# Fourier transforms and gate products of the first block placed between other products, memory value products issued later, selection ranks at other steps

**Profiler page.** How to read it: one execution, slowest core, us unless ns; L and a number is a source line. 1 busy time by engine, 2 the same in 40 slices (tenths; PEclk the granted TensorE clock), 3 DMA queues, 4 the chain that set the end, 5 groups by cost and what they waited for, 6 DMA issues and landing times.

```text
span 3473.8 us, 31418 instructions
## 1 busy us (share of the span) xinstructions
PE 3348.2 (96%) x12282; PEld 1769.3 (51%) x12282; DVE 1724.7 (50%) x3118; ACT 988.2 (28%) x2063; POOL 200.3 (6%) x203
## 2 busy tenths in 40 slices
PE   7999999999999999999999999999999999999997
PEld 3466555565456444543565655664444444444443
DVE  2166192143266361551465674744346656555556
ACT  4354111101354011122477777331211000000001
POOL 0000000020000000200000000000110011201120
PEclk9999999999999999999999999999999999999999
DMA  5100121130000101111101102211001101111012
GB/s 215 60 1 13 59 91 64 50 117 28 29 13 13 35 27 55 43 34 49 40 22 37 38 24 85 73 49 49 25 25 37 49 31 55 37 43 55 30 43 73
DMA packets 53073, 166.28 MB, mean 48 GB/s; under 512 B 5648, under 2 KB 10256, under 8 KB 52253
## 3 DMA queue, kind: packets, MB, share of 16 engines
q1 hardware_dynamic: 48058, 148.37, 12.2%
q10 hardware_dynamic: 4868, 15.91, 1.3%
HBM read 160.01 MB, written 11.32 MB: 49 GB/s over the span
## 4 chain that ended last, share of the span: by engine, by line
PE 87%; DVE 7%; ACT 3%; issue 1%; SPq 1%; DMA 1%; POOL 1%; DVEq 0%; ACTq 0%; POOLq 0%
PE ps L616 25%; PE ps L649 15%; PE ps L1338 14%; PE ps L1099 6%; PE ps L777 4%; PE ps L1111 3%; PE ps L800 2%; PE ps L789 2%; PE ps L981 2%; PE ps L1178 1%; PE ps L1189 1%; PE ps L1123 1%; PE ps L1083 1%; PE ps L1206 1%; PE ps L754 1%
## 5 line engine op out<-in xcount | busy, mean ns | idle before, releaser
L616 PE MATMUL ps<-sb 128*128 128x512 f32 (+1 forms) x2320 | 916.1, 554 | 13.2 <-ACT sb L1677 6.7
L1397 ACT ACTIVATE sb<-ps 128x512 f32<-128x512 f32 (+10 forms) x713 | 359.0, 518 | 1526.9 <-PE ps L616 432.1
L616 PEld LDWEIGHTS ps<-sb 128*128 128x128 f32 x2320 | 442.3, 192 | 479.8 <-issue 455.1
L649 PE MATMUL ps<-sb 128*128 128x512 f32 x1232 | 532.3, 593 | 3.5 <-ACT sb L1397 1.9
L1338 PE MATMUL ps<-sb 128*128 128x512 f32 x1232 | 532.1, 594 | 3.7 <-DVE sb L2775 3.7
L1338 PEld LDWEIGHTS ps<-sb 128*128 128x128 f32 x1232 | 234.5, 191 | 300.3 <-issue 293.2
L649 PEld LDWEIGHTS ps<-sb 128*128 128x128 f32 x1232 | 233.4, 190 | 298.3 <-issue 289.9
L1099 PE MATMUL ps<-sb 128*128 128x512 f32 x512 | 232.0, 599 | 2.5 <-DMA sb<-in_w_in 2.5
L2282 DVE SCALAR_TENSOR_TENSOR sb<-sb 128x1310 f32<-128x1310 f32 (+1 forms) x120 | 161.7, 1427 | 0.0
L1877 ACT ACTIVATE sb<-sb 128x384 int8<-128x384 f32 (+2 forms) x160 | 152.3, 953 | 20.9 <-DVE sb L2590 14.6
L777 PE MATMUL ps<-sb 96*128 96x512 f32 (+1 forms) x400 | 154.7, 521 | 1.6 <-DVE sb L2118 1.6
(11 more groups left out here) (274 smaller groups left out, 3409.1 us busy)
## 6 DMA issues: line engine op xcount, KB each, us to landing
sb<-in_w_in SPq DMA_DIRECT2D x77, 512.0 KB, 3.3
sb<-in_w_ada SPq DMA_DIRECT2D x48, 512.0 KB, 4.4
sb<-in_w_up SPq DMA_DIRECT2D x44, 512.0 KB, 3.4
sb<-in_w_down SPq DMA_DIRECT2D x40, 256.0 KB, 2.8
sb<-in_w_out SPq DMA_DIRECT2D x16, 512.0 KB, 3.5
sb<-in_w_mkv SPq DMA_DIRECT2D x16, 512.0 KB, 3.3
rows_dram<-vec_dram ACTq DMA_DIRECT2D x1, 6906.0 KB
sb<-rows_dram ACTq DMA_DIRECT2D x6, 1024.0 KB, 5.1
```

Source lines behind the costliest of these rows:

```text
L616: ins = mm(ps[:, 0:tn], w[:, k, :], src(k, t0, tn), start=(k == 0), stop=(k == nk - 1))
L649: ins = mm(ps[:, 0:512], stationary(k), moving(k), start=(first and k == 0), stop=(k == h - 1), skip_group_check=not first)
L1397: return act(out, in_, func, scale=scale)
```

**Starting point.**

| what | value |
|---|---|
| median of 3 runs | 3476.09 us |
| the profiled execution's own time | 3475.59 us |
| its span in the trace | 3473.8 us |
| TensorE (PE) matmul busy | 3348.2 us, 96% |
| VectorE (DVE) busy | 1724.7 us, 50% |
| ScalarE (ACT) busy | 988.2 us, 28% |
| GpSimd (POOL) busy | 200.3 us, 6% |
| chain that ended last | PE 87%, DVE 7%, ACT 3% |

**Reference program.**

```python
def reference(...):
    x = first_block(...)      # two layers of _layer, then an RMS norm
    return second_block(x, ...)

def _layer(x, xc, c, c_ctx, p, cos, sin, need_ctx_out):
    ...
    hp = h @ p["w_in"]
    ...
    attn = _block_attention(q, k_all, v_all)
    x = x + gate[:, None, :] * _branches(hp, attn, p)
    ...

def _conv_module(a, p):
    glu = a[..., :CONV_W] * jax.nn.sigmoid(a[..., CONV_W:])
    y = lax.conv_general_dilated(
        glu, p["conv_w"][:, None, :].astype(glu.dtype), window_strides=(1,),
        padding=[(CONV_K // 2, CONV_K // 2)], dimension_numbers=("NWC", "WIO", "NWC"),
        feature_group_count=CONV_W)
    y = y + p["conv_b"]
    y = jax.nn.silu(_layernorm(y, p["conv_ln_g"], p["conv_ln_b"]))
    return y @ p["w_pw"] + p["b_pw"]

def _fourier(f, p):
    b, n, _ = f.shape
    fg = f.astype(jnp.float32).reshape(b, n, FOURIER_GROUPS, FOURIER_GDIM)
    mixed = jnp.fft.fft2(fg, axes=(1, 3), norm="ortho").real.reshape(b, n, FOURIER_W).astype(f.dtype)
    return mixed @ p["w_fourier"] + p["b_fourier"]

def _spatial_gating(uv, p):
    u, v = uv[..., :SGU_W], uv[..., SGU_W:]
    v = _layernorm(v, p["sgu_ln_g"], p["sgu_ln_b"])
    b, n, _ = v.shape
    vc = v.reshape(b, n // CHUNK, CHUNK, SGU_GROUPS, SGU_GDIM)
    mixed = jnp.einsum("gij,bnjgc->bnigc", p["w_s"], vc) + p["b_s"].T[None, None, :, :, None]
    return u * mixed.reshape(b, n, SGU_W)

def _branches(hp, attn, p):
    conv = _conv_module(hp[..., CONV_OFF:FOUR_OFF], p)
    four = _fourier(hp[..., FOUR_OFF:SGU_OFF], p)
    sgu = _spatial_gating(hp[..., SGU_OFF:GATE_OFF], p)
    y = jnp.concatenate([attn, conv, four, sgu], axis=-1) * jax.nn.silu(hp[..., GATE_OFF:])
    return y @ p["w_out"]

def second_block(...):
    h = rmsnorm(x, norm_mix[l])
    x = x + hybrid_mixer(h, ...)          # three attentions, one of them dsa_attention
    h = rmsnorm(x, norm_mem[l])
    x = x + memory_attention(h, rmsnorm(mem, norm_memkv[l]), ...)
    h = rmsnorm(x, norm_ffn[l])
    x = x + conv_ffn(h, ...)
    return rmsnorm(x, norm_final)

# the selection, in dsa_attention:
def dsa_attention(q, k, v, iq, ik, iw, table):
    ...
    score = jnp.einsum('bqhk,bqh->bqk', jax.nn.relu(logits), iwb)
    score = jnp.where(kpos[None, None, :] <= qpos[None, :, None], score, NEG)
    _, idx = lax.top_k(score, topk)
    ...

def memory_attention(h, mem_n, w_mq, w_mkv, w_mo):
    Bn, S, D = h.shape
    q = (h @ w_mq).reshape(Bn, S, MEM_HEADS, MEM_HEAD_DIM)
    k, v = jnp.split(mem_n @ w_mkv, 2, axis=-1)
    k = k.reshape(Bn, -1, MEM_HEADS, MEM_HEAD_DIM)
    v = v.reshape(Bn, -1, MEM_HEADS, MEM_HEAD_DIM)
    s = jnp.einsum('bqhd,bkhd->bhqk', q, k).astype(jnp.float32) * (MEM_HEAD_DIM ** -0.5)
    p = jax.nn.softmax(s, axis=-1)
    o = jnp.einsum('bhqk,bkhd->bqhd', p, v.astype(jnp.float32)).astype(h.dtype).reshape(Bn, S, D)
    return o @ w_mo
```

**Patch.** In the first block, the Fourier features are computed chunk by chunk between the sums of the convolution's normalisation, and ScalarE copies them between its squares and roots. The pointwise products of the convolution move behind the transform. The mixing products of the gate's first chunk go in behind the seventh `sv` tile, those of the second chunk (first layer) behind the last tile, and those of the last chunk behind the first output product; VectorE and GpSimd add the bias and gate in the same order, the last bias now ahead of the first weight sums. The second weight tile of a pair is taken after that. In the memory attention, the first half of a head's value products is issued one unit later and the second half two units later, and ScalarE copies them later too. The ranks of query tiles 5 and 6 go from steps 40 and 51 to 48 and 50, and from step 54 on two pieces instead of three are ranked in a step.

```diff
@@ selection
-RANKED_AT = {34: 2, 36: 3, 38: 4, 40: 5, 51: 6, 54: 7}
+RANKED_AT = {34: 2, 36: 3, 38: 4, 48: 5, 50: 6, 54: 7}
...
-            rank_pieces(n, 2)
+            rank_pieces(n, 1 if n >= 54 else 2)
@@ TensorE: first product of a pair in the output projection
-        def seven_first(st, p):
+        def seven_first(st, p, then=None):
...
+            w = sevens[st, p] = [tile(0)]
             a = psum.take(e, (st, "a", p), (st, "c11", p))
             seven_product(st, p, "p1", a, True, lambda k: w[0][:, k, :], lambda k: seven_source(st, k, 0),
                           lambda k: seven_keys(st, 0, k))
+            if then:
+                then()
+            w.append(tile(1))
...
-            seven_first(st, pairs[0])
+            seven_first(st, pairs[0], then)
@@ TensorE: first block, features (the old block did all features behind norm_sums((l, "cn"), oc, 2))
+            def features(t):
...
+            for c in oc:
+                if c < 2:
+                    features(2 * c)
+                    features(2 * c + 1)
+                if c == 1:
+                    ps = psum.take(e, (l, "ft mid"), (l, "yt mid"))
...
+                if c == 2:
+                    for t in range(8, nt):
+                        ps = psum.take(e, (l, "ft", t), (l, "yt", t))
...
+                norm_sums((l, "cn"), (c,), 2)
...
@@ TensorE: pointwise products, from ahead of the transform to behind it
-            for b in range(2):
-                linear((l, "pw", b), f"w_pw{l}", b, ...
...
                     ins.then_inc(*e.step((l, "mix mm", t)))
+            for b in range(2):
+                linear((l, "pw", b), f"w_pw{l}", b, ...
@@ TensorE: gate (the old loop over all chunks c stood behind all sv products)
+            def spatial_products(c):
...
+            for t in range(nt):
+                ps = psum.take(e, (l, "sv", t), (l, "sv ev", t))
...
+                if t == 6:
+                    spatial_products(0)
+            if l == 0:
+                spatial_products(1)
...
+            seven_run(l, range(3), context if l == 0 else None, context if l == 0 else None,
+                      lambda: spatial_products(len(own) - 1))
@@ TensorE: memory (the products stood in mem_turn, behind the transposes of t % 4 == 3)
+        def mem_product(u, b):
+            if not 0 <= u < len(us) or us[u][1] % 4 != 3:
+                return
+            h, c = us[u][0], us[u][1] // 4
+            ps = psum.take(e, ("mo", h, c, b), ("mo ev", h, c, b))
...
             if u >= 2:
                 mem_turn(*us[u - 2])
+            for b in range(2):
+                mem_product(u - 3 - b, b)
         mem_turn(*us[-2])
         mem_turn(*us[-1])
+        for b in range(2):
+            mem_product(len(us) - 1, b)
@@ ScalarE: norm() calls between(c) behind the squares of a chunk, ahead of its root
+                if between:
+                    between(c)
...
+            def turned_features(c):
+                if c < 2:
+                    for t in (2 * c, 2 * c + 1):
+                        e.wait_ge(*at((l, "ft mm", t)))
+                        copy(yt[:, 4 * t:4 * t + 4, :], ...
...
+                 spans=tuple((ccol(c), CHUNKS[c][1]) for c in range(3)), between=turned_features)
@@ ScalarE: memory
-            if u >= 3:
-                mem_post(*us[u - 3])
+            for b in range(2):
+                mem_post(u - 4 - b, b)
@@ VectorE: first block
+            unfold()
             for b in range(2):
                 for c, (t0, tn) in enumerate(own):
                     branch_out((l, "pw", b), 2 + b, c, tn, vec(("b_pw", l), b))
-            unfold()
...
+            def mixed(c):
...
                 if t >= 1:
                     normed(t - 1)
+                if t == 7:
+                    mixed(0)
             normed(nt - 1)
+            if l == 0:
+                mixed(1)
             e.wait_ge(*at((l, "sv mm", nt - 1)))
             for k in range(2):
                 seven_token_sums(e, v, l, k)
+            mixed(len(own) - 1)
             seven_weight_sums(e, v, l, 0)
-            e.wait_ge(*at((l, "gate vectors")))
-            for c, (t0, tn) in enumerate(own):
...
@@ GpSimd: first block
+            def gated(c):
...
                 g.tensor_tensor(vn[:, t, :], vn[:, t, :], lnb, ALU.add).then_inc(*e.step((l, "vn", t)))
...
+                if t == 7:
+                    gated(0)
+            for c in range(1, len(own)):
+                gated(c)
```

More of the change, by code:

```diff
@@ L651, in seven_product, with tile @@
             ins.then_inc(*e.step((st, "seven", p, name)))
-        def seven_first(st, p):
-            w = [ring.take(e, seven_name(st), seven_index(st, p) + i, 256 * seven_half(st),
-                           (st, "seven", p, "p3")).rearrange("p (k m) -> p k m", m=P) for i in range(2)]
-            sevens[st, p] = w
+        def seven_first(st, p, then=None):
+            def tile(i):
+                return ring.take(e, seven_name(st), seven_index(st, p) + i, 256 * seven_half(st),
+                                 (st, "seven", p, "p3")).rearrange("p (k m) -> p k m", m=P)
+            w = sevens[st, p] = [tile(0)]
             a = psum.take(e, (st, "a", p), (st, "c11", p))
@@ L693, in seven_rest, with seven_run @@
                           lambda k: [(st, "s", p, 3)] + seven_keys(st, 1, h + k))
-        def seven_run(st, pairs, between=None, middle=None):
-            seven_first(st, pairs[0])
+        def seven_run(st, pairs, between=None, middle=None, then=None):
+            seven_first(st, pairs[0], then)
             if not middle:
@@ L915, in first_block @@
                      lambda k: [(l, "conv", k)])
-            norm_sums((l, "cn"), oc, 2)
-            for t in range(4):
+            def features(t):
                 ps = psum.take(e, (l, "ft", t), (l, "yt", t))
@@ L925, in first_block @@
                 ins.then_inc(*e.step((l, "ft mm", t)))
-            ps = psum.take(e, (l, "ft mid"), (l, "yt mid"))
-            for b in range(2):
[L928 to L938, removed]
+            for c in oc:
[5 more added lines that the diff above has]
+                    for b in range(2):
+                        ins = mm(ps[0:1, b * P:(b + 1) * P], fm[:, b, 512:513], cd[:, 0:P], start=True, stop=True)
+                    ins.then_inc(*e.step((l, "ft mid mm")))
+                if c == 2:
+                    for t in range(8, nt):
+                        ps = psum.take(e, (l, "ft", t), (l, "yt", t))
+                        for b in range(2):
+                            e.wait_ge(*at((l, f"f{b}", "ev", c_of(t))))
+                            ins = mm(ps[:, b * 256:(b + 1) * 256], fm[:, b, t * P:(t + 1) * P], cd, start=True, stop=True)
+                        ins.then_inc(*e.step((l, "ft mm", t)))
+                norm_sums((l, "cn"), (c,), 2)
             parts = [[psum.take(e, (l, "half", s, b), (l, "sum read", b) if s else (l, "even part", b)) for b in range(2)]
@@ L969, in first_block @@
                     ins.then_inc(*e.step((l, "mix mm", t)))
+            for b in range(2):
+                linear((l, "pw", b), f"w_pw{l}", b, lambda k, t0, tn: cv[:, k, ccol(c_of(t0 // P)):ccol(c_of(t0 // P)) + tn],
+                       2, own, lambda c: (l, "y", 2 + b, c), lambda c: [(l, "csilu", k, c) for k in range(2)])
             w_in(17, "u0")
@@ L977, in first_block @@
                   for i in range(2)]
[L978 to L983, removed]
-            for c, (t0, tn) in enumerate(own):
+            spatial = []
+            def spatial_products(c):
+                t0, tn = own[c]
+                if c == 0:
+                    spatial.append(ring.take(e, f"w_s{l}", 0, 512, (l, "sg mm", len(own) - 1, 1)).rearrange("p (g i) -> p g i", g=4))
                 for b in range(2):
@@ L991, in first_block @@
                             ins = mm(ps[g * 64:(g + 1) * 64, j * P:(j + 1) * P], vn[:, t0 // P + j, a:a + 64],
-                                     ws[:, 2 * b + g, :], start=True, stop=True)
+                                     spatial[0][:, 2 * b + g, :], start=True, stop=True)
                     ins.then_inc(*e.step((l, "sg mm", c, b)))
+            for t in range(nt):
+                ps = psum.take(e, (l, "sv", t), (l, "sv ev", t))
+                for k in range(KD):
+                    ins = mm(ps[:, 0:256], H[:, k, t * P:(t + 1) * P], wv[k // 4][:, k % 4, :], start=(k == 0), stop=(k == KD - 1))
+                ins.then_inc(*e.step((l, "sv mm", t)))
+                if t == 6:
+                    spatial_products(0)
+            if l == 0:
+                spatial_products(1)
             def y_of(k, t0, tn):
@@ L1005, in context @@
                     block_chunk((l, "out", m), sevens[l, p][i], 2, CHUNKS[2], y_of, KD, (l, "x", m, 2), lambda c: y_keys(l, c), no_keys)
-            seven_run(l, range(3), context if l == 0 else None, context if l == 0 else None)
+            seven_run(l, range(3), context if l == 0 else None, context if l == 0 else None,
```

(58 more changed lines are left out.)

**Outcome.** Run time went down by 1.1%.

The changed kernel takes 3437.18 us (median of 4 runs, 3436.29 to 3442.04), beside 3478.48 us for the kernel before (3475.62 to 3482.92): a ratio of 0.989, 95% interval 0.9878 to 0.9903. That ratio is 38 us less (34 to 42); the two medians lie 41 us apart. The predicted 3453 us was 16 us too slow, and its range ended at 3445.

A forecast was written before the change was run, and what follows sets the result against it. The prediction took TensorE, busy 96% of the span, to bound the kernel, with only its waits able to change. 7.5 (memory) + 10 (Fourier) + 5.5 (gate) + zero (ranks) = 23 us off 3476 gave 3453 us, range 3445 to 3463.

The forecast's parts named there:

- The sum of 23 us: Whole kernel: 7.5 us memory value products, 10 Fourier products, 5.5 gate, zero ranks, off 3476 us.
- The Fourier part was taken as 10 us: Convolution's normalisation: 6.7 us of waits ahead of the pointwise products vanish, most of 5.9 between sums shrinks; 10 us gained.
- taken to shrink to a third: Waits between the normalisation's sums, most of 5.9 us, fall to a third because ScalarE also copies feature results there.
- only TensorE's idle time can change: Whole kernel: TensorE, busy 96% of the span, keeps all its work, so only its waits can shrink.
- The ranks were taken as zero: Ranking steps: TensorE waits little there, largest single wait 2.8 us; zero gain, plus or minus 2 us.
- The later memory products were taken as 7.5 us: Memory attention: value products issued one and two units later lose eight waits on VectorE's copy, 8.7 us; 7.5 us taken.
- A cut was made for a tighter chain through VectorE and ScalarE: Memory value products: 7.5 us taken of 8.7, leaving a little for a chain with less slack between smaller blocks.
- The gate was taken as 5.5 us: Gate: waits of 4.1 us for normalised and 3.6 for gated values; 5.5 us gained, new wait of about 1 us included.
- the forecast's other side: No gain, about 3474 us: longer ScalarE and VectorE chains create new TensorE waits, later ranks delay selection; within 0.2%: 0.07.

**Why the prediction was right in its direction and wrong in its size.**

The kernel became faster mainly by the mechanism that was argued: TensorE's products stayed the same and its waits went. The sum of 23 us was too small. **The main cause of the 38 us is the Fourier part.** Made alone it took 22 us off (ratio 0.9937), beside 11 us for the later memory products (0.9968), 6.6 us for the moved ranks (0.9981) and nothing measurable for the gate (0.9999). The four together make 40 us, which agrees with the whole change's 38, so the parts add up. Against the forecast the Fourier part brought 12 us more, the ranks 6.6 and the memory products 3.5, and the gate 5.5 less: the misses partly cancelled, and 16 us were left.

**The Fourier part was taken as 10 us and brought 22.** Two steps failed. The waits between the normalisation's sums (5.9 us) were taken to shrink to a third, and it was taken that only TensorE's idle time can change, so a wait had no price beyond its length. The waits went whole: 6.7 us ahead of the pointwise products and 5.9 us between the sums became 0 and 0.2, which is 12.4 us. ScalarE's extra copies cost TensorE nothing, because the features fill the time in which it squares. And the products themselves ran faster. The two stretches from the convolution's first sum to the first `sv` product, before (window, its length, PE busy with count, ..., granted clock, DMA share, GB/s):

```profile
591.43:693.07 101.64, 94.51 (x287) 53.38 (x286) 20.42 (x33) 20.24 (x37) 0.00 (x0) 0.93 0.15 51
1301.92:1384.38 82.46, 77.19 (x206) 37.32 (x205) 15.91 (x23) 15.80 (x24) 0.00 (x0) 0.92 0.16 51
```

The same work with the Fourier part alone:

```profile
593.11:684.82 91.71, 91.69 (x287) 51.96 (x287) 20.43 (x33) 19.68 (x37) 0.00 (x0) 0.96 0.15 50
1293.66:1367.73 74.07, 74.07 (x205) 35.93 (x204) 15.91 (x23) 15.69 (x24) 0.00 (x0) 0.95 0.14 46
```

Together they took 184.1 us and take 165.8: 18.3 us less, of which 12.4 are idle time and 5.9 are busy time for the same products. (Three kernels that leave this code alone took 183.1 to 183.3 us, so about 1 us is chance.) TensorE in the first layer before (start us, us, line, count, idle before; L590 are the sums, L923 and L934 the features, L616 the pointwise products):

```profile
599.66 2.70 PE L590 MATMUL ps<-sb 128*128 128x512 f32 x4 [1.96 <-ACT sb L1411]
604.10 2.08 PE L590 MATMUL ps<-sb 128*128 128x256 f32 x4 [1.75 <-ACT sb L1411]
605.97 4.53 PE L923 MATMUL ps<-sb 128*128 128x128 f32 x32
...
616.37 8.83 PE L616 MATMUL ps<-sb 128*128 128x512 f32 x24 [3.42 <-ACT sb L1677]
```

The sums and features after, without a gap (L928 is the old L923):

```profile
596.83 1.95 PE L928 MATMUL ps<-sb 128*128 128x128 f32 x16
598.61 1.89 PE L590 MATMUL ps<-sb 128*128 128x512 f32 x4
600.33 1.95 PE L928 MATMUL ps<-sb 128*128 128x128 f32 x16
...
602.74 1.99 PE L590 MATMUL ps<-sb 128*128 128x512 f32 x4
...
606.47 1.13 PE L590 MATMUL ps<-sb 128*128 128x256 f32 x4
```

Four products of 256 columns took 2.08 us and take 1.13, the 32 feature products 4.53 us and 3.90. Behind the waits the clock had been granted at its lower level, 1.2 GHz, for a while: from 600 to 608 us its mean was 0.57 before, and from 595 to 620 us it is 1.00 after. By the rows above, the clock not granted in the two stretches fell from 13.7 us (0.07 x 102 + 0.08 x 82) to 7.4 (0.04 x 92 + 0.05 x 74), about as much as the busy time. That this is a price of its own was shown by filling the same waits with useless products in the old order: the kernel took 3469.66 us, 5.9 us less (2.8 to 9.0). So in the trace 12.4 us are waits and 5 to 6 are clock. The other 4 of the 22 us lie within the interval, 17 to 26 us. A part of them may be clock as well: the profiled execution was the slowest of the five with the Fourier part alone, 3459.15 us at a mean granted clock of 0.991, and the two fastest, 3453.44 and 3453.73 us, had 0.993.

The Trainium skill, page "TensorE: Matmul & The Clock Gate", section "Part 1: The HAM clock gate", says that the lower rate is the default state and that activity of the engine releases it. The trace agrees as far as the waits go, with the 0.57 and 1.00 above; the last section has a fall without a wait.

**The ranks were taken as zero and brought 6.6 us.** The step that failed was to take them at nothing because TensorE's largest single wait there was 2.8 us, on VectorE. That wait is not the ranks' and stays. Theirs were three of 2.3 to 2.4 us, two of which came by way of ScalarE; without them the waits of that stretch fell from 12.7 to 6.6 us. The timeline before, at the steps that ranked query tile 5 (L2517 to L2528 are ranks, L2425 begins the next bound, L1877 counts with it, L1397 copies PSUM):

```profile
2072.62 0.35 DVE L2517 TENSOR_SCALAR sb<-sb 128x256 f32<-128x256 f32 x1
...
2074.83 0.56 DVE L2528 TENSOR_SCALAR sb<-sb 128x768 f32<-128x768 f32 x1
...
2075.97 0.16 DVE L2425 TENSOR_TENSOR sb<-sb 128x2 f32<-128x2 f32 x1
...
2076.81 1.13 ACT L1877 ACTIVATE sb<-sb 128x896 int8<-128x896 f32 x1 [4.02 <-DVE sb L2590]
...
2077.95 1.23 ACT L1877 ACTIVATE sb<-sb 128x1024 int8<-128x1024 f32 x1
...
2079.17 0.95 ACT L1397 ACTIVATE sb<-ps 128x128 f32<-128x128 f32 x3
2079.48 0.33 PE L1189 MATMUL ps<-sb 128*128 128x128 f32 x1 [2.40 <-ACT sb L1397]
```

VectorE ranks first and narrows the bound after; ScalarE stands idle for 4.02 us until then, and only behind two counts of 2.4 us does it come to the copy that TensorE waits for. With tile 5 ranked eight steps later that wait is gone.

The other two stand at the ranks of tile 7 (2207 to 2227 us), from which the change takes a piece out of every step. At the first, VectorE makes all eight counts of two pieces (L2500, 5.0 us with what follows) before it normalises the scores (L2592) that TensorE needs:

```profile
2211.34 0.54 DVE L2500 TENSOR_SCALAR_CACHE_REDUCE sb<-sb 128x256 f32<-128x256 f32 x1
...
2212.64 0.49 DVE L2592 TENSOR_SCALAR sb<-sb 128x512 f32<-128x512 f32 x1
...
2213.18 0.33 PE L1189 MATMUL ps<-sb 128*128 128x128 f32 x1 [2.38 <-DVE sb L2592]
```

With the ranks alone moved it makes four counts, normalises, and makes the other four. At the second, at 2230.45 us, ScalarE first stands idle for 3.71 us until VectorE, behind the last ranks, has its scores, and TensorE waits 2.27 us for ScalarE's copy. Which of the moves removed which wait is read from these times; all were made in one run.

**The later memory products were taken as 7.5 us and brought 11.** The mechanism was right; a size was off. A cut was made for a tighter chain through VectorE and ScalarE, which did not come: with this part alone a group of four units went from 9.34 to 8.05 us, and the whole stretch from 77.9 to 68.0 us. The eight waits of 8.7 us became one of 0.6, and the smaller waits ahead of the transposes shrank too, from 2.2 to 1.4 us in all. The measured 11 us have an interval of 7 to 16, so it is the trace that shows more than 7.5. In the whole change the stretch takes 69.7 us (2444.25 to 2513.93), because its last eight products fall to the lower clock and take 5.37 us instead of 3.67.

**The gate was taken as 5.5 us and brought none that could be measured** (2.8 us slower to 3.5 us faster). The step that failed is that gating the first chunks early shortens the waits. In the second layer, the output products behind the first pair begin only when VectorE, after the last `sv` tile, has normalised it, formed token sums, weight sums and token sums again. From the end of the `sv` products to the last of these waits it was 1412.1 to 1433.05 us, 20.95 us, and is 1393.56 to 1414.51 us, 20.95 us. GpSimd's 3.7 us left this chain, but all four bias additions now stand in it (2.6 us, before 0.7), and six of its sums, before four, run beside GpSimd and take 8.9 us (before 5.2). The mixing products that moved ahead of the last `sv` tile delay its end by their own 1.9 us, so that layer loses; its new wait of 2.2 us is for the weight sums, which VectorE's last additions now precede. This is the one place where the forecast's other side, a new wait in the place of the old one, came true. In the first layer the way from the last `sv` product to the context's products fell from 19.0 us (727.7 to 746.67) to 13.7 (720.9 to 734.62), of which 2.0 are the mixing products moved ahead; about 3 us are won, and 3.5 us are still waited for gated chunks.

**What to carry to other kernels.**

Where TensorE bounds a kernel, price a wait inside a busy stretch at its length and at what the clock does behind it: read the granted clock of the stretch and compare the same product's duration inside it and elsewhere. Before work is moved ahead of a wait, find the chain that ends the wait; if its start moves back by what was moved in, nothing is gained. A wait on one engine can be set by another that only delays that engine's queue, so an edit on VectorE is judged by what stands behind it on ScalarE, not only by TensorE's waits on VectorE.

**What the runs showed of the hardware.**

Useless work can make a kernel faster: 26 extra products of 256 columns in waits of 1.75 to 3.4 us took 5.9 us off (ratio 0.9983, 0.9974 to 0.9992).

The scatter between executions of one kernel goes with the granted clock. Of 21 executions of the kernel before, the two slowest, 3481.95 and 3482.01 us, had a mean of 0.987, and the four at 0.990 took 3472.73 to 3475.14 us.

The clock also falls where the trace shows no wait. After the change, the mean granted clock is 0.57 from 625 to 633 us, with TensorE shown busy for all 8.00 us; before it fell, from 623 us on, the engine ran products of one and two columns. This stretch was there before too (0.62 from 641 to 650 us), and no run here tried to take it away.

VectorE's sums of two SBUF inputs slow down beside GpSimd. In the timeline of the changed kernel:

```profile
1398.76 3.38 POOL L2917 TENSOR_TENSOR sb<-sb 128x512 f32<-128x512 f32 x2
...
1399.38 1.64 DVE L563 TENSOR_TENSOR sb<-sb 128x512 f32<-128x512 f32 x1
...
1403.93 0.69 DVE L563 TENSOR_TENSOR sb<-sb 128x512 f32<-128x512 f32 x1
```

The same sum takes 1.64 us during GpSimd's products and 0.69 us after them, on the chain that held back the gate. The Trainium skill, page "SBUF — State Buffer", section "Who interferes with whom", says that a VectorE instruction with two SBUF inputs contends with a GpSimd instruction that reads SBUF; the 1.64 and 0.69 us agree.
